# Neighbourhood attention with projection products gathered into one place per step of two row tiles

**Profile.** One profiled execution on the slowest core, in us unless ns is written; L12 is line 12 of the kernel. 1 busy time (PEld: TensorE's weight loads), 2 busy tenths in 40 slices (PEclk: granted clock), 3 DMA queues, 4 the chain that ended last, 5 costly groups with the idle time before them and its releaser, 6 DMA issues.

```text
span 2203.9 us, 32067 instructions
## 1 busy us (share of the span) xinstructions
PE 2181.2 (99%) x11494; PEld 1789.1 (81%) x11494; DVE 1331.8 (60%) x2183; ACT 937.0 (43%) x1889; POOL 1275.1 (58%) x1023
## 2 busy tenths in 40 slices
PE   9999999999999999999999999999999999999998
PEld 8788888888888888888889867668878888888887
DVE  7896666657644444676854456664675444447767
ACT  6633233365232333344663355564723233234454
POOL 1276655678988888200335785736798878870001
PEclk9999999999999999999999999999999999999999
DMA  8011112553343333743453523345433433348334
GB/s 334 30 39 48 60 56 87 172 185 98 138 156 108 100 107 100 279 161 97 130 163 106 147 59 74 92 135 184 149 110 118 148 115 101 101 128 317 96 100 162
DMA packets 130971, 280.37 MB, mean 127 GB/s; under 512 B 31983, under 2 KB 46590, under 8 KB 128766
## 3 DMA queue, kind: packets, MB, share of 16 engines
q1 hardware_dynamic: 130814, 278.33, 38.8%
HBM read 207.76 MB, written 70.54 MB: 126 GB/s over the span
## 4 chain that ended last, share of the span: by engine, by line
PE 92%; POOL 4%; issue 1%; ACT 1%; DVE 1%; DMA 0%; SPq 0%; POOLq 0%; DVEq 0%; ACTq 0%
PE PS L3014 28%; PE PS L3016 27%; PE PS L3015 27%; PE PS L3288 2%; POOL OPS L1204 2%; PE PS L3557 1%; PE PS L3539 1%; PE PS L3454 1%; PE PS L3275 1%; PE PS L3321 1%; POOL TW L1228 1%; PE PS L3441 1%; PE PS L3465 0%; PE PS L3469 0%; PE PS L3467 0%
## 5 line engine op out<-in xcount | busy, mean ns | idle before, releaser
L3014 PE MATMUL PS<-AOP,OPS 128*128 128x512 f32 x1216 | 474.4, 390 | 1.1 <-POOL OPS L1204 0.5
L3016 PE MATMUL PS<-AOP,OPS 128*128 128x512 f32 x1216 | 473.2, 389 | 0.0
L3015 PE MATMUL PS<-AOP,OPS 128*128 128x512 f32 x1216 | 473.1, 389 | 0.0
L1204 POOL TENSOR_TENSOR OPS<-TW,OPS 128x512 fp32r<-128x512 f32 x174 | 263.2, 1527 | 78.3 <-ACT OPS L1678 77.1
L3014 PEld LDWEIGHTS PS<-AOP,OPS 128*128 128x128 f32 x1216 | 228.3, 188 | 51.3 <-POOL OPS L1204 2.4
L3016 PEld LDWEIGHTS PS<-AOP,OPS 128*128 128x128 f32 x1216 | 228.3, 188 | 47.7
L3015 PEld LDWEIGHTS PS<-AOP,OPS 128*128 128x128 f32 x1216 | 228.3, 188 | 46.9
L1678 ACT ACTIVATE OPS<-TW 128x512 fp32r<-128x512 f32 x176 | 106.6, 628 | 342.1 <-POOL TW L1228 319.8
L3014 PE MATMUL PS<-OPS 128*128 128x512 f32 x584 | 227.7, 390 | 0.3
L3016 PE MATMUL PS<-OPS 128*128 128x512 f32 x584 | 227.3, 389 | 0.0
L3015 PE MATMUL PS<-OPS 128*128 128x512 f32 x584 | 227.2, 389 | 0.0
(11 more groups left out here) (373 smaller groups left out, 4857.7 us busy)
## 6 DMA issues: line engine op xcount, KB each, us to landing
stage<-in_w SPq DMA_DIRECT2D x100, 512.0 KB, 3.9
hidden_scratch<-HT SPq DMA_DIRECT2D x154, 256.0 KB, 2.2
SRAW<-hidden_scratch SPq DMA_DIRECT2D x154, 256.0 KB, 2.7
stage<-in_wpack SPq DMA_DIRECT2D x76, 512.0 KB, 4.0
BW<-in_w SPq DMA_DIRECT2D x16, 1024.0 KB, 7.7
h_scratch<-Hb SPq DMA_DIRECT2D x24, 512.0 KB, 3.9
Hb<-h_scratch SPq DMA_DIRECT2D x24, 512.0 KB, 6.2
cat_scratch<-OC SPq DMA_DIRECT2D x14, 512.0 KB, 3.0
```

What stands on the lines that cost most here:

```text
L1204: pool.tensor_tensor(place[:, 1, :], w1_operand(l, j, p), place[:, 0, :].bitcast(F32), ALU.subtract)\
L3014: pe.matmul(dst, stat[0], mov[0], start=start, stop=False, skip_group_check=onto)
L3015: pe.matmul(dst, stat[0], mov[1], start=False, stop=False, skip_group_check=onto)
L3016: return pe.matmul(dst, stat[1], mov[0], start=False, stop=stop, skip_group_check=onto)
```

**Starting point.**

| | before |
|---|---|
| time, median of 3 | 2204.97 us (2203.87 to 2206.89) |
| profiled execution, time / span | 2205.68 us / 2203.9 us |
| TensorE busy, share of the span | 2181.2 us, 99% |
| VectorE / ScalarE / GpSimd busy | 60% / 43% / 58% |
| granted TensorE clock, mean | 0.998 of full |
| attention tiles of this layer | about 1264.6 to 1490 us of the span |

**Reference program.**

```python
def na_layer(a, mem_k, mem_v, w_in, w_out, rpb):
    proj = a @ w_in                      # 1024 x 1024 tokens by width
    q, k, v, mq = jnp.split(proj, [TOK_WIDTH, 2 * TOK_WIDTH, 3 * TOK_WIDTH], axis=-1)
    o = neighbourhood_attention(to_heads(q, 12), to_heads(k, 12), to_heads(v, 12), rpb)
    m = memory_attention(mq, mem_k, mem_v)
    return jnp.concatenate([from_heads(o), m], axis=-1) @ w_out
# per query row of the 16 x 64 token grid, in neighbourhood_attention:
    s = jnp.where(mask, q . k_blk + bias, -1e30)
    p = jax.nn.softmax(s, axis=(-2, -1))
    o = p . v_blk
```

**Modification.** The pieces of the block products of tiles 16 to 78 are issued once in a step, 3 or 4 together, between the turning of T - 3 and the scores of T; none stands between the turning of T - 2 and the next one of T - 1. The pieces of the first pair and of the output projection stay where they were. Beside that some items move in the lists of ScalarE, VectorE and GpSimd. The weights' high and low parts and the sums are the same ones; in GpSimd's list the order of low parts, sums and bias tables is another.

```diff
--- before.py
+++ after.py
@@ -456,7 +456,7 @@
             return [item for at, item in enumerate(FIRST) if sum(cost[:at]) * steps // sum(cost) == t]
 
         SPLIT_AT = (-3, -1, 1, 3, 6, 9, 13, 15)
-        LO_AT = (-2, 0, 2, 4, 8, 10, 14, 16)
+        LO_AT = (-3, 0, 2, 4, 8, 10, 14, 16)
 
         def next_unit(T):
 
@@ -1537,21 +1537,19 @@
                 pair_sum(i, "7")
                 pair_lo(7 * i)
                 if i == 0:
-                    first_lo("6", 0)
-                    first_lo("6", 1)
+                    for k in range(4):
+                        first_lo("6", k)
                 pair_lo(7 * i + 1)
-                if i == 0:
-                    first_lo("6", 2)
-                    first_lo("6", 3)
-                for p in "564":
-                    pair_sum(i, p)
+                pair_sum(i, "5")
                 pair_lo(7 * i + 2)
+                pair_sum(i, "6")
+                pair_sum(i, "4")
+                pair_lo(7 * i + 3)
                 if i + 2 < HP:
-                    mask_bias(i + 2, (0, 1))
-                pair_lo(7 * i + 3)
+                    mask_bias(i + 2, (0,))
                 pair_lo(7 * i + 4)
                 if i + 2 < HP:
-                    mask_bias(i + 2, (2, 3))
+                    mask_bias(i + 2, (1, 2, 3))
                 pair_lo(7 * i + 5)
                 pair_lo(7 * i + 6)
             los(U_OUT1 + 2)
@@ -2186,14 +2184,14 @@
                     pair_hi(7 * i + HI_AT[T % ROWS])
                 i = T // ROWS - 1
                 if 0 <= i < HP - 2:
-                    if T % ROWS == 1:
+                    if T % ROWS == 2:
                         pair_one(i)
-                    if T % ROWS == 5:
+                    if T % ROWS == 6:
                         pair_queries(i, 0)
                     if T % ROWS == 13:
                         pair_queries(i, 1)
-                if t in (-5, 0):
-                    his(U_OUT1 + (1 if t else 3))
+                if t in (-5, -1, 5):
+                    his(U_OUT1 + 1 + (-5, -1, 5).index(t))
                 if t in SPLIT_AT:
                     cat_split(1, [SPLIT_AT.index(t)])
                 if t in (6, 12, 17):
@@ -3590,9 +3588,9 @@
                 piece, t = T + 1, T - (HP - 1) * ROWS
                 if piece < ROWS:
                     project(U_NAH + 2 + piece // KD, piece % KD)
-                elif piece < (HP - 1) * ROWS:
-                    i, at_p = divmod(piece - ROWS, ROWS)
-                    for m in range(28 * at_p // ROWS, 28 * (at_p + 1) // ROWS):
+                elif piece < (HP - 1) * ROWS and T % 2 == 0:
+                    i, at_p = divmod((T - ROWS) // 2, ROWS // 2)
+                    for m in range(28 * at_p // (ROWS // 2), 28 * (at_p + 1) // (ROWS // 2)):
                         pair_product(7 * i + m // 4, m % 4)
                 if 0 <= t + 1 < LAST:
                     for m in range(28 * (t + 1) // LAST, 28 * (t + 2) // LAST):
```

**Estimate beforehand.** The prediction took TensorE, busy 35.90 of 36.00 us in an undisturbed block, to bound the kernel. Its terms summed to 2205 + 22 - 4 - 1 = 2222 us; it stated 2220 us, range 2203 to 2230.

**Outcome.** Change in run time: +0.77%.

| | before | changed |
|---|---|---|
| time, median | 2205.14 us (2203.87 to 2206.89, 4 runs) | 2222.77 us (2221.13 to 2223.26, 4 runs) |
| ratio to before | 1 | 1.0077, 95% interval 1.0064 to 1.0089 |
| profiled execution, time / span | 2205.68 / 2203.9 us | 2221.13 / 2219.3 us |
| TensorE busy | 2181.2 us, 99% | 2182.0 us, 98% |
| granted TensorE clock, mean | 0.998 | 0.999 |

The kernel became 17.6 us (0.8%) slower. TensorE is busy for as long as before (2182.0 against 2181.2 us), at nearly the same mean clock. So nothing got more costly by itself; there is idle time instead. The list of what TensorE waited for, of the changed kernel, from 1264 to 1510 us (total us, times, longest), shows it; it answers to the one row.

What follows compares the result with a forecast made beforehand.

Steps and rivals of the forecast that it cites:

- The wait of a step: Between the two turnings of a step: 0.78 us uncovered wait less 0.1 us, 0.68 x 32 steps = 22 us added.
- one saved switch between turning and products: In each step of tiles 16 to 78, TensorE switches once less between turning and products, saving about 0.1 us (estimate).
- What makes the copy late: On ScalarE, the exponential of the new scores precedes the copy; narrow copy ends at 1345.13, turning could be followed at 1344.46.
- Gain of 4 us: First block: TensorE waited 4.0 us for GpSimd's low parts; low part 3 ahead of bias masks removes nearly all.
- Gain of 1 us at the output projection: Output projection's first operands come a tile earlier, worth perhaps 1 us.
- The instructions that read product results moved with the products: All projection results are still ready at the tiles that read them, because their readers moved too; no cost counted.
- The strongest case for a faster kernel: Copies return almost in time; saved switches (3 us) and removed waits (4 to 5 us) count alone: near 2198 us; faster 0.11.

**Why the prediction was right, and where its reasons were not.**

The main cause of the measured loss: with no product between the turning (the transposes) of one tile's probabilities and the turning of the next, TensorE waits out the round trip through the single PSUM bank that both write. The turning takes 0.44 us (narrow tiles), ScalarE's copy out of the bank 0.38 us, and the next turning starts 1.00 us behind the first, where a product could have started after 0.19 us. The changed kernel shows 32 such waits, 20.9 us in sum, one for each step of two tiles; putting one piece of three products back between the turnings cut the waits for the copy from 18.6 us to 0.4 us and the time from 2222.77 to 2206.22 us.

Point by point:

- *The wait of a step, 0.68 us in 32 steps, 22 us in all.* Right in kind and somewhat too small. In the two undisturbed blocks of 8 steps (16 tiles) the change costs 6.0 us each, 0.75 us a step, which would be 24 us over 32 steps. The wait was read from the trace of before, up to the end of the copy. The hand-over behind it was left out: the next turning starts 0.15 us after that end. With it TensorE loses 0.81 us in a narrow step (1.00 - 0.19) and 0.98 in a wide one (1.27 - 0.29), 0.90 in the mean. The difference to the 0.75 us measured, 0.15 us, would be what one saved switch between turning and products gives back, where 0.1 had been estimated.
- *What makes the copy late: the exponential of the new scores holds ScalarE.* Wrong. With the copy put ahead of the exponential and the normalisation ahead of the peak, the kernel took 2223.58 us, no less than the changed one, the waits for the copy were 20.6 us (20.9 in the changed kernel), and in a narrow step the next turning still started 1.00 us after the first. The exponential happened to end when the turning did (1344.15 + 0.46 and its accumulator read, against 1344.27 + 0.44 in the trace of before). The prediction took the later-issued of two coinciding ends for the cause. The number survived because the ends coincide.
- *Gain of 4 us because GpSimd's low part comes ahead of the bias tables.* The waits did go, but the reason was mostly another, and the term was too small. With the gathered products alone and GpSimd's old order, the wait for low parts was already down from 4.0 to 1.5 us. And the waits had cost more than their length. In the kernel before, the 16 tiles in which they stood took 5.9 us longer than the next 16: behind the longer wait (3.26 us) TensorE's granted clock was 0.50 from 1318 to 1320 us, and the work there took 1.4 us more than at 1.00. In the changed kernel that difference is 0.8 us, so 5.1 us came back, not 4. With the new order and the products back in two places, a wait of 2.2 us moved to a later low part, which now stood behind three bias tables; the kernel then took 2206.81 us, no less than before. The new waits in these 16 tiles are 8 as in the next ones and cost 6.0 us there; less the 5.1 us, that is the 0.9 us by which these tiles became longer.
- *Gain of 1 us at the output projection.* Tiles 64 to 80 took 41.05 us in the changed kernel and 42.17 us with the gathered products alone; a wait of 1.0 us is gone from them, and one of 0.6 us behind them. The size is right; the two totals (2222.77 and 2224.66 us) alone would not separate it.
- *The instructions that read product results moved with the products, so no result comes late.* It holds for the gathered products, where only one wait of 0.4 us for ScalarE's moved copy of the keys is left. The same copy, a tile later, costs 0.6 to 1.1 us in every 16 tiles once the products are in two places again.
- *The strongest case for a faster kernel, 2198 us.* It needed the copies to come back almost in time. They came 0.8 us too late for TensorE in a narrow step.

The sum of 2222 us stood against 2222.77 us measured, and the stated 2220 us is 2.8 us below it. It held because the largest term was read from rows. That it came so close is partly luck: by the lengths of the blocks the terms were 24.0 - 5.1 - 1.1 = 17.8 us (17.6 measured), and not 22 - 4 - 1 = 17, so the cost and the gains were both taken too small, and one reason and the source of one gain were wrong.

**What to carry to other kernels.**

Before two instructions of one engine are brought together, look at what the work between them covers: if both use the same buffer, the least distance between them is the producer's own time, the consumer's time and the hand-overs, here 1.0 to 1.3 us, and filler of about that length (one piece of 0.7 us was enough) belongs between them. Gathering work into fewer, longer stretches saved some 0.15 us a step here (a difference, not measured by itself) and uncovered 0.90 us. Where a long wait is to be removed, look at the granted clock behind it as well: here the waits of 4.0 us had made their stretch 5.9 us longer.

**What the runs showed of the hardware that was not expected.**

In a narrow step of the changed kernel VectorE's normalisation of 128 x 256 (L2562) took 0.96 us, and the shortest of this line over all its widths is 0.319 us. In that step GpSimd ran its subtraction from 1343.74 to 1345.01, and the normalisation, begun at 1344.20, ended at 1345.16, just behind it. In the kernel with the normalisation put ahead of the peak, another of 128 x 256 took 0.80 us beside the same kind of instruction:

```profile
1342.07 1.30 POOL L1508 TENSOR_TENSOR na_op<-na_sum,na_op 128x512 fp32r<-128x512 f32 x1 [8.20 <-ACT na_op L2145]
...
1342.72 0.80 DVE L2562 TENSOR_SCALAR SB<-SB,rowinv 128x256 f32<-128x256 f32 x1
```

It ends at 1343.52, 0.15 us behind GpSimd's 1343.37. Over the attention tiles of the changed kernel the 33 normalisations with no GpSimd instruction beside them took 0.32 to 0.40 us; from tile 16 to tile 80, 29 of the 31 that took over 0.5 us (up to 1.47) ended 0.12 to 0.21 us behind the end of a GpSimd instruction. The Trainium skill, "SBUF — State Buffer", section "SBUF: two separate sides", calls the port pair that VectorE and GpSimd share an exclusive lock and not a split of bandwidth, so that, of two instructions that use it, the one that comes second blocks for the other's whole instruction; these rows agree with that. That the lock is the cause was not tested by itself. In the changed kernel the long normalisation ended together with the copy, and so the profile named VectorE in 4 of the 32 waits, although VectorE did not set them.
